# Second layer's gates: projection at the head of the chunk, one running sum over 512 frames, VectorE's part in four pieces

## The chip, the cores and the metric

The kernel runs on the 8 cores of one Trainium2 chip, each core with one of the 8 prompt streams and one of the 8 sample streams; the cores exchange nothing. The time is the device time in microseconds of the slowest core.

## What is computed

Two layers, each with a norm ahead and a norm behind and a residual sum. The first is a pooling mixer and a chunk-band attention; the change leaves its computation alone. The second is an mLSTM in its chunkwise form with four heads. What matters here is how its gates are used (per head, b the running sum of the log forget gate over a chunk, ig the input gate):

```python
lf = log_sigmoid(gates[..., ML_HEADS:])
b = cumsum(lf)                        # within a chunk
dmat = where(causal, b[t] - b[s] + ig[s], -inf)
inter = b + m                         # m: running stabiliser
m_t = maximum(inter, max(dmat))
a = exp(inter - m_t)
s = einsum(q, k) * exp(dmat - m_t)
h = (a * (C @ q) + s @ v) / maximum(|a * (n @ q) + sum(s)|, exp(-m_t))
m_new = maximum(b[-1] + m, max(b[-1] - b + ig))
C_new = exp(b[-1] + m - m_new) * C + (v * exp(b[-1] - b + ig - m_new)) @ k
```

## The kernel before

Each engine runs its own list of steps; the lists come from one order that `plan` and `l1_order` write out ahead of time. A step is a tuple such as ("k", c, 0), and every engine that has a part in it does that part at that place in its queue. Engines meet through semaphores (`S[...].at(...)` is waited for, `.tick(...)` raises it). A queue is in order: an instruction that waits holds up all that stand behind it.

The second layer goes over the 4096 prompt frames in 32 chunks of 128 frames and then over the 32 sample frames (chunk "s"). `chunk(n)` writes the order of chunk n. It mixes the dense projections of chunk n (k, q, v, o, z: two halves each, 512 columns a half), the recurrence of chunk n-1 (S: scores; ro: readout; ln, ln2, hc: the norm over a head; upd 0 to 7: update of the state Cf; outm, outT) and the output projection "out" of chunk n-2.

- On TensorE ("PE") the projections are L1568 and L1547 (q), the output projection L1578, S L1600, ro L1610 and L1615, upd L1623.
- On VectorE ("DVE") each upd has L1940, which adds the product in PSUM (pN, two banks) to Cf; upd n may start on TensorE when L1940 of upd n-2 has read that bank. wv (L1867, L1870) is the value times its gate factor, ln is L1902 to L1918, y (L1953) scales the output projection, zg is L1876 and L1880.
- On ScalarE ("ACT") L1665 copies k and q out of PSUM, L1704 is the tanh of o and z, L1736 the copy of the state (cb), L1747 hc, L1757 the square of the output projection ahead of y.

Projections, S, and the gate steps take PSUM banks from a ring of four, `banks.ring`, in the order of the steps: a step waits until the step four places before it in the ring has been read out. `DENSE` steps also count down `later`: `after(n, step)` puts a step behind the n-th next dense step.

The gates of four chunks (a tile of 512 frames) are computed at once, in every fourth chunk (n = 3, 7, ..., 27, and in 31 for "s"), for the tile that follows. "gate" (L1558) projects 32 small matmuls into one bank. "g1" takes ig out (L1804, DVE) and computes the negated log forget gate (L1712 Exp and L1715 Ln on ACT, with a table load). "g2" is the work on 4 partitions x 512: running sums per chunk (L1814, four scans), c = ig + sum (L1824), its maximum per chunk (L1826), the stabiliser m over the four chunks (L1828), the maxima Mt (L1831), dd (L1833), Mt subtracted from both halves of AC (L1836, two instructions), and on ACT the exponentials of dd (L1721) and AC (L1722). "gT" builds ddg (L1842, DVE) and transposes on TensorE (L1588, L1590); "g4" copies the result to gsb (L1857), which wv, ln, cb and upd of the next four chunks read. The order is:

```python
if kind == "gate" and s[1] != 0:
    for n, name in ((1, "g1"), (2, "g2"), (8, "gT"), (9, "g4")):
        after(n, (name, s[1]))
```

So g1 stands behind the second q, g2 behind the first v, gT behind the second o, g4 behind the second z. For tile 0 the order is written out in the body of `l1_order`, beside the last steps of the first layer.

## Time and profile before

| | us |
|---|---|
| median of 2 runs | 1625.77 (1618.3 and 1633.24) |
| the profiled execution's own time | 1624.2 |
| its span (slowest core, core 4) | 1622.7 |
| span of the other cores | 1598.6 to 1614.5 |
| PE busy in the span | 1446.7 (89%) |
| DVE busy | 929.8 (57%) |
| ACT busy | 828.8 (51%) |
| POOL busy | 286.6 (18%) |

The second layer takes the span from about 720 us on. Rows of the timeline give the start in the span, the duration, engine, line of the kernel, operation, output<-inputs, and in brackets how long the engine stood idle before and what ended that. Rows of windows give the stretch, its length, busy time and (x instructions) of each engine, then the granted TensorE clock (PEclk, 1.00 is full speed, 2.4 GHz; 0.50 is the lower level, 1.2 GHz), the share of the DMA engines and GB/s. Rows of waits say who waited for whom: total us, times, longest.

### The profile page before, as it was taken

How to read it: one execution, taken by the hardware profiler on the slowest of the kernel's cores; microseconds unless marked ns; L12 is line 12 of the kernel's file. 1: busy time of each engine (PE TensorE's matmuls, PEld its weight loads, DVE VectorE, ACT ScalarE, POOL GpSimd, SP SyncE). 2: the span in 40 equal slices, each digit the busy share in tenths (PEclk: the TensorE clock that was granted, in tenths of full speed). 3: DMA queues.
4: the chain of work that ended last, by engine and by line, in shares of the span. 5: the costliest groups of instructions: out<-in, count | busy, mean ns of one | idle time of the engine just before them, and what ended most of it. 6: DMA issues, size and time to landing. Idle time of an engine off the chain costs nothing.

```text
span 1622.7 us, 32140 instructions; the slowest of 8 cores (1598.6 to 1622.7 us)
## 1 busy us (share of the span) xinstructions
PE 1446.7 (89%) x10021; PEld 775.8 (48%) x10167; DVE 929.8 (57%) x2165; ACT 828.8 (51%) x1403; POOL 286.6 (18%) x551
## 2 busy tenths in 40 slices
PE   4789988999999988668899999999999999999973
PEld 2234444444444444324555556555555555555531
DVE  2546554655554555545566756667566665666652
ACT  3346555665646555443445555555555555544521
POOL 2303313231313131120111111111111111101000
PEclk9899999999999999788999999999999999999996
DMA  9747574847565648973424244243433434222122
GB/s 195 116 85 140 122 147 96 188 107 172 109 157 105 162 77 169 271 217 95 106 65 114 79 103 104 73 103 87 105 81 96 100 77 108 66 61 78 54 80 74
DMA packets 206807, 184.42 MB, mean 114 GB/s; under 512 B 160877, under 2 KB 172421, under 8 KB 205874
## 3 DMA queue, kind: packets, MB, share of 16 engines
q1 hardware_dynamic: 186498, 147.55, 35.7%
q0 software_dynamic: 20144, 34.81, 12.6%
q8 instruction: 86, 1.41, 0.4%
q14 instruction: 79, 0.65, 0.2%
HBM read 128.82 MB, written 50.79 MB: 111 GB/s over the span
## 4 chain that ended last, share of the span: by engine, by line
PE 69%; DMA 12%; DVE 6%; issue 6%; ACT 5%; SPq 1%; POOL 0%; DVEq 0%; ACTq 0%; POOLq 0%
PE pD L1568 25%; PE pD L731 12%; PE pD L1547 7%; PE pD L1578 6%; PE pD L746 6%; DMA mixedT<-att 4%; PE pD L739 3%; PE pN L1623 2%; DMA W<-w0in 2%; PE pS L794 2%; DMA xr<-xp 2%; PE pS L1610 2%; PE pN L808 1%; DMA x1d<-xq 1%; DMA W<-h 1%
## 5 line engine op out<-in xcount | busy, mean ns | idle before, releaser
L1568 PE MATMUL pD<-W,hTa 128*128 128x512 bf16 (+1 forms) x1113 | 265.6, 386 | 2.3 <-issue 0.2
L731 PE MATMUL pD<-W 128*128 128x512 bf16 x1000 | 239.2, 388 | 16.2 <-DVE W L1129 13.0
L1568 PE MATMUL pD<-W,hTb 128*128 128x512 bf16 x927 | 226.1, 391 | 1.7
L1185 DVE TENSOR_TENSOR ex<-ex,E 128x512 bf16<-128x512 bf16 (+2 forms) x156 | 78.8, 505 | 189.9 <-ACT ex L959 189.5
L959 ACT ACTIVATE ex<-pS 128x1024 bf16<-128x1024 f32 (+3 forms) x156 | 154.2, 989 | 42.8 <-PE pS L794 40.4
L1568 PEld LDWEIGHTS pD<-W,hTa 128*128 128x128 bf16 (+1 forms) x1152 | 112.4, 99 | 125.7 <-issue 10.6
L731 PEld LDWEIGHTS pD<-W 128*128 128x128 bf16 x1024 | 97.2, 99 | 135.0 <-issue 33.1
L746 PE MATMUL pD<-W,mixedT 128*128 128x512 bf16 x493 | 124.8, 402 | 23.7 <-DMA mixedT<-att 18.1
L1568 PEld LDWEIGHTS pD<-W,hTb 128*128 128x128 bf16 x960 | 94.6, 100 | 104.8 <-issue 9.7
L739 PE MATMUL pD<-W 128*128 128x512 bf16 x522 | 128.4, 389 | 15.2 <-DVE W L1129 7.2
L1578 PE MATMUL pD<-W,outT 128*128 128x512 bf16 (+1 forms) x526 | 130.4, 393 | 10.5 <-DMA outT<-outm 6.2
L1940 DVE SCALAR_TENSOR_TENSOR Cf<-Cf,gsb,pN 128x257 f32<-128x257 f32 x256 | 112.0, 479 | 42.5 <-PE pN L1623 41.5
L1997 POOL TENSOR_TENSOR ln<-ln,nhalf 128x2 f32<-128x2 f32 (+1 forms) x66 | 46.0, 697 | 488.1 <-DVE ln L1918 488.1
L1757 ACT ACTIVATE junk<-pD 128x512 bf16<-128x512 f32 (+1 forms) x66 | 39.2, 594 | 150.7 <-PE pD L1578 150.0
L746 PEld LDWEIGHTS pD<-W,mixedT 128*128 128x128 bf16 x512 | 49.1, 102 | 87.6 <-issue 41.0
L739 PEld LDWEIGHTS pD<-W 128*128 128x128 bf16 x544 | 50.1, 99 | 77.9 <-issue 27.9
L1578 PEld LDWEIGHTS pD<-W,outT 128*128 128x128 bf16 (+1 forms) x528 | 52.7, 100 | 70.2 <-issue 18.7
L1736 ACT ACTIVATE Cb<-Cf,gsb 128x514 bf16<-128x514 f32 x128 | 85.0, 717 | 0.0
L1747 ACT ACTIVATE hc<-pS,ln 128x256 f32<-128x256 f32 (+1 forms) x132 | 67.2, 561 | 34.8 <-DVE ln L1924 34.8
L1704 ACT ACTIVATE to<-pD 128x512 f32<-128x512 f32 (+1 forms) x66 | 39.4, 597 | 87.1 <-PE pD L1568 82.8
L1867 DVE TENSOR_TENSOR wv<-pD,gsb 128x512 bf16<-128x512 f32 (+1 forms) x66 | 45.6, 692 | 64.4 <-PE pD L1568 64.4
L808 PEld LDWEIGHTS pN<-Vr,ex 128*128 128x128 bf16 x1200 | 58.6, 100 | 48.9 <-issue 17.9
(200 smaller groups left out, 2240.2 us busy)
## 6 DMA issues: line engine op xcount, KB each, us to landing
xr<-xp SPq DMA_DIRECT2D x32, 512.0 KB, 5.5
xq<-xp SPq DMA_DIRECT2D x32, 512.0 KB, 6.2
x1d<-xq SPq DMA_DIRECT2D x32, 512.0 KB, 4.1
...
```

What stands on the lines that cost most here:

```text
L731: i = e.matmul(out=out, lhsT=w[:, kc, c * 128:(c + 1) * 128], rhs=rhs[:, kc, :], start=kc == 0, stop=kc == 7)
L739: i = e.matmul(out=bank(key)[0:nt, :], lhsT=lhs[:, kc, :], rhs=w[:, kc, :], start=kc == 0, stop=kc == 7)
L746: i = e.matmul(out=bank(key)[0:nt, :], lhsT=chunk(kc), rhs=W[:, 3, kc, hf * 512:(hf + 1) * 512], start=kc == 0, stop=kc == 7)
L808: t = e.matmul(out=pN[:, hh, i * 65:(i + 1) * 65], lhsT=ex[:, b, hh, i * 128:(i + 1) * 128], rhs=Vr[:, blk, 2 * hp + hh, :], start=j == 0 ...
L959: e.activation(out=ex[:, b, :, c0:512], in_=pS[:, :, c0:512], func=AF.Exp, scale=0.125).then_inc(*S["a_exp"].tick(s[1:]))
L1185: e.tensor_tensor(out=x, in0=x, in1=t, op=ALU.mult).then_inc(*S["v_PT"].tick(s[1:]))
L1547: i = e.matmul(out=ring(s)[:, f4 * 128:f4 * 128 + nt], lhsT=w1("q")[:, kc, fc * 128:(fc + 1) * 128], rhs=hT1(c)[:, kc, 0:nt], start=kc == ...
L1568: i = e.matmul(out=ring(s)[0:nt, :], lhsT=hT1(c)[:, kc, 0:nt], rhs=w[:, kc, :], start=kc == 0, stop=kc == 7)
L1578: i = e.matmul(out=ring(s)[0:nt, :], lhsT=outT[:, kc, 0:nt], rhs=w[:, kc, :], start=kc == 0, stop=kc == 7)
L1736: e.activation(out=Cb[:, sl2(c), hh, :, :], in_=CF(c)[:, hh, :, :], func=AF.Copy, scale=gsb[:, par(tile_of(c)), k:k + 1]).then_inc(*S["a_C ...
L1747: i = e.activation(out=hc[0:nt, hh * 256:(hh + 1) * 256], in_=pS[0:nt, b, 0:256], func=AF.Identity, scale=ln[0:nt, 3, hh:hh + 1], bias=ln[ ...
L1940: e.scalar_tensor_tensor(out=CF(c)[:, hh, cc, :], in0=CF(c)[:, hh, cc, :], scalar=gsb[:, par(tile_of(c)), k:k + 1], in1=pN[:, cc, 0:257], ...
```

## The change

"gate" moves from the middle of the chunk to its head, ahead of the first k, and "g1" behind the first k. The running sum of the forget gate is one scan over the tile's 512 frames and no longer starts anew in each chunk; m is kept relative to that sum, so a per-tile maximum scan over the four chunk maxima gives the stabiliser, and the sum's last value is taken off only once per tile. The maximum is not subtracted on VectorE any more: its negative Mn is the bias of the exponentials, one per chunk. VectorE's part of the old g2 becomes four steps with places of their own: gs (sum), gc (c), gm (maxima, Mn, m, dd), gd (ddg). ScalarE's part is ge, between the two halves of the output projection. gT moves to behind upd 7, and g4 to behind the second o. The stabiliser's tile `mall` gets a row of its own for the sample, so its load waits for nothing.

```diff
@@ -406,10 +406,7 @@
         order.append((1, s))
         if kind in DENSE:
             passed()
-        if kind == "gate" and s[1] != 0:
-            for n, name in ((1, "g1"), (2, "g2"), (8, "gT"), (9, "g4")):
-                after(n, (name, s[1]))
-        elif kind == "k" and s[2] == 1:
+        if kind == "k" and s[2] == 1:
             after(1, ("kT", s[1]))
         elif kind == "z":
             after(1, ("zg", s[1], s[2]))
...
@@ -428,9 +425,12 @@
 
     def chunk(n):
         c = CHUNKS[n]
-        gate = [("gate", tile_of(CHUNKS[n + 1]))] if n + 1 < len(CHUNKS) and n % 4 == 3 else []
+        nxt = [tile_of(CHUNKS[n + 1])] if n + 1 < len(CHUNKS) and n % 4 == 3 else []
+
+        def gates(*names):
+            return [(x, r) for r in nxt for x in names]
         out = [("xq", CHUNKS[n - 2]), ("out", CHUNKS[n - 2], 0), ("out", CHUNKS[n - 2], 1)] if n >= 2 else []
-        seq = [("k", c, 0)]
+        seq = gates("gate") + [("k", c, 0)] + gates("g1")
         seq += have(n - 1, ("S",))
         seq += have(n + 5, ("sq",))
         seq += [("k", c, 1)]
...
@@ -439,20 +439,24 @@
         seq += have(n - 1, ("ro", 0), ("ln", 0))
         seq += have(n + 5, ("h",)) + have(n + 7, ("ld",))
         seq += [("q", c, 0)]
-        seq += gate
         seq += have(n - 1, ("ln2", 0), ("hc", 0))
         seq += have(n - 1, ("upd", 0), ("upd", 1))
         seq += [("q", c, 1)]
         seq += have(n - 1, ("upd", 2), ("upd", 3))
+        seq += gates("gs")
         seq += [("v", c, 0)]
         if c == "s":
             seq += [("cin", 0), ("cin", 1), ("cin", 2)]
         seq += have(n, ("cb", 0)) + have(n, ("cb", 1)) if c != "s" else []
+        seq += gates("gc")
         seq += [("v", c, 1)]
         if c == "s":
             seq += [("cin", 3), ("cin", 4)]
+        seq += gates("gm")
         seq += out[:2]
+        seq += gates("ge")
         seq += have(n - 1, ("ro", 1), ("ln", 1))
+        seq += gates("gd")
         seq += out[2:]
         seq += have(n - 1, ("ln2", 1))
         seq += [("o", c, 0)]
...
@@ -460,7 +464,9 @@
         seq += have(n - 1, ("upd", 4), ("upd", 5))
         seq += [("z", c, 0)]
         seq += have(n - 1, ("upd", 6), ("upd", 7))
+        seq += gates("gT")
         seq += [("o", c, 1)]
+        seq += gates("g4")
         seq += have(n, ("cb", 2)) + have(n, ("cb", 3)) if c != "s" else have(n, *[("cb", hh) for hh in range(4)])
         seq += have(n - 1, ("outm",)) + have(n - 1, ("outT",))
         seq += [("z", c, 1)]
...
@@ -500,11 +506,13 @@
     yield
     put(("g1", 0))
     yield
-    put(("g2", 0))
+    for s in ("gs", "gc", "gm", "ge"):
+        put((s, 0))
     put(("ws", "z"))
     yield
     put(("o", 0, 0))
     prepare(5)
+    put(("gd", 0))
     put(("z", 0, 0))
     put(("gT", 0))
     put(("ws", "v"))
...
@@ -1460,8 +1468,8 @@
             tz = sb("tz", [128, 2, 512], F32, st1)
             AC = sb("AC", [4, 2, 512], F32, st1)
             Bt = sb("Bt", [4, 512], F32, st1)
-            mall = sb("mall", [4, 2, 5], F32, st1)
-            Mt = sb("Mt", [4, 4], F32, st1)
+            mall = sb("mall", [4, 3, 6], F32, st1)
+            Mn = sb("Mn", [4, 4], F32, st1)
             gmx = sb("gmx", [4, 4], F32, st1)
             dd = sb("dd", [4, 4], F32, st1)
             ddg = sb("ddg", [4, 4, 4], F32, st1)
...
@@ -1713,13 +1724,16 @@
                         emptied(("gate", r), S["a_m"], "e", r)
                         q.wait_ge(*S["a_m"].now())
                         e.activation(out=Bt[:, 0:n], in_=Bt[:, 0:n], func=AF.Ln, bias=1.0, scale=1.0).then_inc(*S["a_m"].tick("sp", r))
-                    elif kind == "g2":
+                    elif kind == "ge":
                         r = s[1]
-                        n = 512 if r != "s" else NS
-                        nch = len(tile_chunks(r))
-                        q.wait_ge(*S["v_m"].at("sub", r))
+                        cs = tile_chunks(r)
+                        nch, nt = len(cs), rows_of(cs[0])
+                        q.wait_ge(*S["v_m"].at("dd", r))
                         e.activation(out=dd[:, 0:nch], in_=dd[:, 0:nch], func=AF.Exp).then_inc(*S["a_m"].tick("dd", r))
-                        e.activation(out=AC[:, :, 0:n], in_=AC[:, :, 0:n], func=AF.Exp).then_inc(*S["a_m"].tick("ac", r))
+                        for j in range(nch):
+                            x = AC[:, :, j * nt:(j + 1) * nt]
+                            i = e.activation(out=x, in_=x, func=AF.Exp, bias=Mn[:, j:j + 1], scale=1.0)
+                        i.then_inc(*S["a_m"].tick("ac", r))
                     elif kind == "cb":
                         c, hh = s[1:]
                         if c == "s":
...
@@ -1803,42 +1817,43 @@
                             q.wait_ge(*S["pe_S"].at("gT", tile_before(r)))
                         e.tensor_scalar(out=AC[:, 0, 0:n], in0=ring(("gate", r))[32:36, 0:n], scalar1=bgc[32:36, :], scalar2=None,
                                         op0=ALU.add).then_inc(*S["v_m"].tick("ig", r))
-                    elif kind == "g2":
+                    elif kind == "gs":
+                        r = s[1]
+                        n = 512 if r != "s" else NS
+                        q.wait_ge(*S["a_m"].at("sp", r))
+                        e.tensor_tensor_scan(out=AC[:, 1, 0:n], data0=ones4[:, 0:1].to_broadcast([4, n]), data1=Bt[:, 0:n], initial=0.0,
+                                             op0=ALU.mult, op1=ALU.add).then_inc(*S["v_m"].tick("bc", r))
+                    elif kind == "gc":
+                        r = s[1]
+                        n = 512 if r != "s" else NS
+                        q.wait_ge(*S["v_m"].at("bc", r))
+                        e.tensor_tensor(out=AC[:, 0, 0:n], in0=AC[:, 0, 0:n], in1=AC[:, 1, 0:n], op=ALU.add).then_inc(*S["v_m"].tick("c", r))
+                    elif kind == "gm":
                         r = s[1]
                         cs = tile_chunks(r)
                         nch, nt = len(cs), rows_of(cs[0])
                         n = nch * nt
-                        m0 = par(r)
-                        q.wait_ge(*S["a_m"].at("sp", r))
-                        for j in range(nch):
-                            i = e.tensor_tensor_scan(out=AC[:, 1, j * nt:(j + 1) * nt], data0=ones4[:, 0:nt], data1=Bt[:, j * nt:(j + 1) * nt], initial=0.0,
-                                                     op0=ALU.mult, op1=ALU.add)
-                        i.then_inc(*S["v_m"].tick("bc", r))
+                        m = mall[:, m_row(r), :]
                         if r == "s":
                             q.wait_ge(*S["d_sm"].at("sm"))
                         else:
                             q.wait_ge(*S["g_set"].at("m"))
-                            if r:
-                                e.tensor_copy(out=mall[:, m0, 0:1], in_=mall[:, 1 - m0, 4:5]).then_inc(*S["v_m"].tick("m0", r))
-                        q.wait_ge(*S["v_m"].now())
-                        e.tensor_tensor(out=AC[:, 0, 0:n], in0=AC[:, 0, 0:n], in1=AC[:, 1, 0:n], op=ALU.add).then_inc(*S["v_m"].tick("c", r))
-                        q.wait_ge(*S["v_m"].now())
+                        q.wait_ge(*S["v_m"].at("c", r))
                         e.tensor_reduce(out=gmx[:, 0:nch], in_=AC[:, 0, 0:n].rearrange("p (j t) -> p j t", t=nt), axis=AX.X, op=ALU.max).then_inc(*S["v_m"].tick("gmax", r))
                         q.wait_ge(*S["v_m"].now())
-                        e.tensor_tensor_scan(out=mall[:, m0, 1:1 + nch], data0=gmx[:, 0:nch], data1=AC[:, 1, 0:n].rearrange("p (j t) -> p j t", t=nt)[:, :, nt - 1],
-                                             initial=mall[:, m0, 0:1], op0=ALU.max, op1=ALU.subtract).then_inc(*S["v_m"].tick("m", r))
+                        e.tensor_tensor_scan(out=m[:, 1:1 + nch], data0=gmx[:, 0:nch], data1=gmx[:, 0:nch], initial=m[:, 0:1], op0=ALU.max,
+                                             op1=ALU.max).then_inc(*S["v_m"].tick("M", r))
                         q.wait_ge(*S["v_m"].now())
-                        e.tensor_tensor(out=Mt[:, 0:nch], in0=gmx[:, 0:nch], in1=mall[:, m0, 0:nch], op=ALU.max).then_inc(*S["v_m"].tick("M", r))
-                        q.wait_ge(*S["v_m"].now())
-                        e.tensor_tensor(out=dd[:, 0:nch], in0=mall[:, m0, 0:nch], in1=Mt[:, 0:nch], op=ALU.subtract)
-                        for a in range(2):
-                            x = AC[:, a, 0:n].rearrange("p (j t) -> p j t", t=nt)
-                            i = e.tensor_tensor(out=x, in0=x, in1=Mt[:, 0:nch].unsqueeze(2).to_broadcast([4, nch, nt]), op=ALU.subtract)
-                        i.then_inc(*S["v_m"].tick("sub", r))
-                    elif kind == "gT":
+                        e.tensor_scalar(out=Mn[:, 0:nch], in0=m[:, 1:1 + nch], scalar1=-1.0, scalar2=None, op0=ALU.mult)
+                        last = m[:, 5:6] if r == "s" else mall[:, 1 - m_row(r), 0:1]
+                        e.tensor_tensor(out=last, in0=m[:, nch:nch + 1], in1=AC[:, 1, n - 1:n], op=ALU.subtract).then_inc(*S["v_m"].tick("m", r))
+                        e.tensor_tensor(out=dd[:, 0:nch], in0=m[:, 0:nch], in1=m[:, 1:1 + nch], op=ALU.subtract).then_inc(*S["v_m"].tick("dd", r))
+                    elif kind == "gd":
                         r = s[1]
                         nch = len(tile_chunks(r))
                         q.wait_ge(*S["a_m"].at("dd", r))
+                        if tile_before(r) is not None:
+                            q.wait_ge(*S["pe_S"].at("gT", tile_before(r)))
                         e.tensor_tensor(out=ddg[:, 0:nch, :], in0=dd[:, 0:nch].unsqueeze(2).to_broadcast([4, nch, 4]),
                                         in1=identf[0:4, 0:4].unsqueeze(1).to_broadcast([4, nch, 4]), op=ALU.mult).then_inc(*S["v_m"].tick("ddg", r))
                     elif kind == "g4":
```

Besides, `m_row` picks the row of `mall`, and the loads and stores of `mall` name the new places.

**VectorE, chunk 3**, from the first v's wv to the second's (AC, Bt, mall, Mt, gmx, dd are the gate tiles; wv the gated value; the list names scans SCALAR_TENSOR_TENSOR). Before:

```order
L1867 TENSOR_TENSOR wv<-pD,gsb 128x2x256
L1870 CAST wv<-gsb 128x2
L1814 SCALAR_TENSOR_TENSOR AC<-ones,Bt 4x128 x4
L1822 COPY mall<-mall 4x1
L1824 TENSOR_TENSOR AC<-AC 4x512
L1826 TENSOR_REDUCE gmx<-AC 4x4
L1828 SCALAR_TENSOR_TENSOR mall<-gmx,mall,AC 4x4
L1831 TENSOR_TENSOR Mt<-gmx,mall 4x4
L1833 TENSOR_TENSOR dd<-mall,Mt 4x4
L1836 TENSOR_TENSOR AC<-AC,Mt 4x512 x2
L1867 TENSOR_TENSOR wv<-pD,gsb 128x2x256
L1870 CAST wv<-gsb 128x2
```

Now, from Cf of upd 0 to 3 on:

```order
L1955 SCALAR_TENSOR_TENSOR Cf<-Cf,gsb,pN 128x257 x4
L1824 SCALAR_TENSOR_TENSOR AC<-ones,Bt 4x512
L1882 TENSOR_TENSOR wv<-pD,gsb 128x2x256
L1885 CAST wv<-gsb 128x2
L1830 TENSOR_TENSOR AC<-AC 4x512
L1882 TENSOR_TENSOR wv<-pD,gsb 128x2x256
L1885 CAST wv<-gsb 128x2
L1842 TENSOR_REDUCE gmx<-AC 4x4
L1844 SCALAR_TENSOR_TENSOR mall<-gmx,mall 4x4
L1847 TENSOR_SCALAR Mn<-mall 4x4
L1849 TENSOR_TENSOR mall<-mall,AC 4x1
L1850 TENSOR_TENSOR dd<-mall 4x4
```

All of the gate work, twelve instructions, stood between the two wv; now one scan stands ahead of the first wv, the addition between the two, and the reduction with four small ones behind the second.

**TensorE, the head of chunk 3** (L1558 before and L1569 now is the gate's projection with Wg; S is kT against qT). Before:

```order
L1568 MATMUL pD<-W,hTa 128x512 x16
L1568 MATMUL pD<-W,hTb 128x512 x8
L1600 MATMUL pD<-qT,kT 128x128 x8
L1568 MATMUL pD<-W,hTb 128x512 x8
L1610 MATMUL pS<-Cb,qT 128x257 x4
L1615 MATMUL pS<-wv,St 128x257 x2
L1547 MATMUL pD<-hTb,W 128x128 x32
L1558 MATMUL pD<-hTb,Wg 36x128 x16
L1558 MATMUL pD<-hTa,Wg 36x128 x16
```

Now:

```order
L1579 MATMUL pD<-W,hTa 128x512 x16
L1569 MATMUL pD<-hTb,Wg 36x128 x16
L1569 MATMUL pD<-hTa,Wg 36x128 x16
L1579 MATMUL pD<-W,hTb 128x512 x8
L1611 MATMUL pD<-qT,kT 128x128 x8
L1579 MATMUL pD<-W,hTb 128x512 x8
L1621 MATMUL pS<-Cb,qT 128x257 x4
L1626 MATMUL pS<-wv,St 128x257 x2
L1558 MATMUL pD<-hTb,W 128x128 x32
```

The projection of the gates has moved from behind the first q to ahead of the first k.

**ScalarE, chunk 3**, from the second q's copy to the first o's tanh. Before:

```order
L1665 ACTIVATE qT<-pD 128x512
L1712 ACTIVATE Bt<-pD,c_t 4x512
L1715 ACTIVATE Bt<-Bt 4x512
L1721 ACTIVATE dd<-dd 4x4
L1722 ACTIVATE AC<-AC 4x1024
L1736 ACTIVATE Cb<-Cf,gsb 128x514 x2
L1757 ACTIVATE junk,pms<-pD 128x512 x2
L1704 ACTIVATE to<-pD 128x512
```

Now, where Exp and Ln on Bt already stand behind the first k's copy:

```order
L1761 ACTIVATE hc<-pS,ln 128x256 x2
L1676 ACTIVATE qT<-pD 128x512
L1750 ACTIVATE Cb<-Cf,gsb 128x514 x2
L1771 ACTIVATE junk,pms<-pD 128x512
L1732 ACTIVATE dd<-dd 4x4
L1735 ACTIVATE AC<-AC,Mn 4x2x128 x4
L1771 ACTIVATE junk,pms<-pD 128x512
L1715 ACTIVATE to<-pD 128x512
```

The exponentials have moved from ahead of Cb to between the two squares (junk) of the output projection, and are four on 4 x 2 x 128.

## Rows read from the trace of the kernel before

**Rows 1.** Cores: us from first to last instruction, mean granted clock.
```profile
core 4: 1622.7 us, clock 0.949
```

**Rows 2.** Windows: chunks 3 to 27; chunks 3, 4, 7, 15, "s".
```profile
799.87:1445.73 645.86, 625.52 (x4540) 366.21 (x4594) 417.05 (x1131) 346.75 (x617) 79.20 (x175) 0.98 0.37 91
799.87:831.99 32.12, 29.87 (x213) 17.37 (x214) 20.58 (x58) 17.40 (x29) 3.19 (x7) 0.89 0.34 83
831.99:855.90 23.91, 23.63 (x170) 13.81 (x172) 15.03 (x41) 12.49 (x23) 3.15 (x7) 1.00 0.33 89
903.73:932.66 28.93, 26.67 (x214) 16.23 (x214) 20.58 (x57) 17.40 (x29) 3.19 (x7) 1.00 0.32 83
1108.26:1138.72 30.46, 28.20 (x214) 16.60 (x215) 20.61 (x57) 17.40 (x29) 3.19 (x7) 0.94 0.34 87
1542.16:1569.22 27.06, 24.85 (x181) 13.11 (x182) 15.97 (x44) 7.50 (x17) 2.34 (x5) 0.94 0.27 76
```

**Rows 3.** Waits, whole second layer: total, times, longest.
```profile
PE pD L1588 <- DVE ddg L1842: 10.9, 1, 10.9
```

**Rows 4.** Waits, chunks 3 to 27: total, times, longest.
```profile
PE pN L1623 <- DVE Cf L1940: 14.4, 8, 2.0
```

**Rows 5.** Timeline, chunk 3 (with gates): start, duration, engine, line.
```profile
810.00 1.28 ACT L1715 ACT_TABLE_LOAD   x1
...
812.02 1.36 DVE L1814 TENSOR_TENSOR_SCAN AC<-ones,Bt 4x128 f32<-4x128 f32 x4 [0.53 <-ACT Bt L1715]
...
813.53 0.68 DVE L1824 TENSOR_TENSOR AC<-AC 4x512 f32<-4x512 f32 x1
...
814.31 0.67 DVE L1826 TENSOR_REDUCE gmx<-AC 4x4 f32<-4x512 f32 x1
...
815.75 1.27 DVE L1836 TENSOR_TENSOR AC<-AC,Mt 4x512 f32<-4x512 f32 x2
...
817.62 0.14 DVE L1902 COPY ln<-pS 128x2 f32<-128x2 f32 x1
...
820.23 0.69 DVE L1953 TENSOR_TENSOR ysb<-pD,gpost_t 128x512 f32<-128x512 f32 x1 [0.81 <-ACT junk L1757]
...
821.55 0.86 DVE L1940 SCALAR_TENSOR_TENSOR Cf<-Cf,gsb,pN 128x257 f32<-128x257 f32 x2
...
822.17 0.66 PE L1623 MATMUL pN<-wv,ktok 128*128 128x257 bf16 x2 [2.03 <-DVE Cf L1940]
```

**Rows 6.** Timeline, chunk 4 (without gates).
```profile
832.25 0.60 ACT L1665 ACTIVATE ktok<-pD 128x512 bf16<-128x512 f32 x1 [1.16 <-PE pD L1568]
...
834.84 1.95 PE L1547 MATMUL pD<-hTb,W 128*128 128x128 bf16 x32
...
841.31 0.69 DVE L1867 TENSOR_TENSOR wv<-pD,gsb 128x512 bf16<-128x512 f32 x1 [1.24 <-PE pD L1568]
...
842.97 0.69 DVE L1867 TENSOR_TENSOR wv<-pD,gsb 128x512 bf16<-128x512 f32 x1 [0.89 <-PE pD L1568]
...
845.44 0.16 DVE L1902 COPY ln<-pS 128x2 f32<-128x2 f32 x1 [1.70 <-PE pS L1615]
...
849.01 0.87 DVE L1940 SCALAR_TENSOR_TENSOR Cf<-Cf,gsb,pN 128x257 f32<-128x257 f32 x2
...
850.50 0.39 PE L1623 MATMUL pN<-wv,ktok 128*128 128x257 bf16 x2
```

**Rows 7.** Windows of 4 us, PE alone: PEclk, DMA share, GB/s last.
```profile
820.00:824.00 4.00, 1.85 (x8) 0.94 0.01 2
824.00:828.00 4.00, 4.00 (x17) 0.50 0.34 135
```

**Rows 8.** Instructions by line: min/median/max ns, first and last start.
```profile
L1814 DVE TENSOR_TENSOR_SCAN AC<-ones,Bt x33: 206/386/414, 709.6 to 1527.5; 4x128 f32<-4x128 f32 x32, 4x32 f32<-4x32 f32 x1
...
L1722 ACT ACTIVATE AC<-AC x9: 238/1040/1040, 714.8 to 1529.5; 4x1024 f32<-4x1024 f32 x8, 4x64 f32<-4x64 f32 x1
```

**Rows 9.** The same of one line more.
```profile
L1712 ACT ACTIVATE Bt<-pD,c_t x9: 263/663/679, 703.9 to 1525.3; 4x512 f32<-4x512 f32 x8, 4x32 f32<-4x32 f32 x1
```

7 lines of the change are left out of this document (4 added, 3 removed).

## The prediction

> **What bounds the kernel.** I read the page first (which engine is full, where the granted clock dips), then the windows of the second layer cut at each S of TensorE, so that one window is one chunk, then the waits of TensorE, then the timelines of a chunk with gates and of the next one without, side by side. In the second layer TensorE is nearly always at work. A chunk without gates takes 23.91 us, 23.63 of them busy, at a granted clock of 1.00 [rows 2]: TensorE bounds it, and nothing that another engine saves there is worth anything. The chunks with gates are another thing. They take 32.12, 28.93 or 30.46 us [rows 2], and two things are in the difference that are not work.
>
> First a wait. In chunks 3 to 27 TensorE waits 14.4 us for L1940, Cf: seven times 2.03 or 2.04 us, once in each chunk with gates, and one of 0.2 [rows 4]. In chunk 3 upd 6 starts at 822.17 after 2.03 us of nothing [rows 5]. Why Cf is late can be followed on VectorE. In chunk 4, which has no gates, VectorE is idle for 1.24 us ahead of the first wv, 0.89 ahead of the second and 1.70 ahead of ln, and Cf of upd 4 starts at 849.01, so that its 0.87 us end well before upd 6 at 850.50 [rows 6]. In chunk 3 the gate work stands in one block from 812.02 to 817.0; ln starts only at 817.62 [rows 5], behind the second wv that the block has held up. ScalarE is held up too: its exponentials wait for that block, so the square of the output projection is late, y waits 0.81 us more for it and starts at 820.23, Cf at 821.55 [rows 5]. TensorE has long run out of the z that covers it.
>
> Second the clock. The granted clock is 1.00 ahead of the wait and falls to 0.50 (1.2 GHz) after it: 0.94 in the 4 us that hold the wait, 0.50 in the next [rows 7], with TensorE busy all through. Chunk 7 has the same wait and keeps a mean clock of 1.00: it takes 28.93 us, where chunk 3 (clock 0.89) takes 32.12 and chunk 15 (0.94) takes 30.46 [rows 2]. So the half clock costs 3.2 us in a chunk like 3 and 1.5 in a chunk like 15, above the wait.
>
> **The change part by part.**
>
> *Projection moved to the head.* The same 32 small matmuls run in another place: 0. At the head it takes a ring bank. It is read there by L1804 and Exp; q's first half, four places on, needs that bank. In chunk 4, q starts at 834.84 and the copy of k ends at 832.85 [rows 6]; Exp, 0.66 us [rows 9], now stands right behind that copy, done at about 833.6. The cover is 1.2 us. If it were gone, each microsecond would be seven in the time. Behind Exp stand the table load (1.28 us [rows 5]) and Ln, 2.6 us in all ahead of the square of x, k's second copy, h, hc and q's copies. None is wanted soon: k is transposed for the next chunk's S, h for a chunk five places on, hc has until the second readout, which stands behind the v halves.
>
> *The sum in one scan.* Four scans of 128 take 1.36 us [rows 5]. By 206 ns at 32 elements and 386 at 128 [rows 8], 1.88 ns each, one of 512 is 206 + 480 x 1.88 = 1.11 us. Bounds: 0.94 (four times the slope times 128, without the fixed part) to 1.36. It has the 1.24 us gap ahead of the first wv. Ln is done by 836, so it does not wait.
>
> *The rest of VectorE's part.* The addition is 0.68 us [rows 5], in the gap of 0.89. Reduction, scan and two small instructions took from 814.31 to 815.75, 1.44 us [rows 5]; now there is one small instruction more, at least 0.05 and at most 0.2 us: 1.5 to 1.65, in the gap of 1.70. The subtractions (1.27 us [rows 5]) are gone. So each piece fits the gap that it is put in, by 0.13, 0.2 and 0.05 to 0.2 us. ddg, 0.16 us, goes from behind Cf to ahead of y. A piece that overruns by a little holds up ln, and Cf of upd 4 has its own slack: its first instruction ends at 849.5, 1.0 us ahead of upd 6 [rows 6]. The misfit of all pieces together may be 0.8 us before TensorE waits at all.
>
> *Four exponentials with a bias.* ScalarE: by 238 ns at 64 elements and 1040 at 1024 [rows 8], 0.84 ns each, one of 256 is 0.40 us, four are 1.6, against 1.04. With what Exp with a bias takes over that line (0.66 us for 512 [rows 9], against 238 + 448 x 0.84 = 0.61) it is 1.8. They stand between the squares of the two out halves; the second square would start about 0.3 us later than in chunk 4, inside the same slack. gT comes behind upd 7, after 850.5 on chunk 4's clock, and they end by 847.5. Cost on the path: 0, bounds 0 to 0.5 us a tile.
>
> *Moved gT and g4.* The same instructions on TensorE; both bring gsb earlier than it is wanted. 0.
>
> *Tile 0.* TensorE waits 10.9 us there for ddg [rows 3], but in VectorE's list ddg stands behind the residual sum of the first layer's last rows, which wait for their load, before and after the change. 0.
>
> **The sum.** The stretch of chunks 3 to 27 takes 645.86 us [rows 2]; less 18 plain chunks of 23.91, 430.4, the seven with gates take 215.5. Without wait and half clock such a chunk is chunk 7 less its wait, 28.93 - 2.06 (14.4 / 7) = 26.87 us. From below it is bounded by its busy time of 26.67, from above by a plain chunk plus the difference of busy time, 23.91 + 26.67 - 23.63 = 26.95 [rows 2]. I take 26.87: 188.1 for seven, 27.4 less. Bounds 26.8 and 28.8. The window of chunk "s" with its 27.06 us and clock 0.94 [rows 2] has no gates and stays.
>
> Against the profiled execution, 1624.2 us (span 1622.7 [rows 1]), that gives 1596.8; it stands 0.1% under the median of 1625.77, and from the median it gives 1598.4. I forecast 1598, 1.7% less.
>
> **Rivals.**
>
> *A part of the wait stays (16 in 100).* For it: the pieces fit with no more than 0.2 us each, and more instructions stand on ScalarE ahead of the second square. Against it: 0.8 us of slack behind them. If the fixed parts add up to 1.5 us more, TensorE waits 0.7 us a tile, 5 us in all: 1603. If the clock still falls after that short wait, six times by 1.5 to 3.2 us (13.0 in all: 215.5 less seven times 28.93), it is 1616. The Trainium skill speaks for this rival: "VectorE: DVE Perf Modes", on the trn2 errata, says that SBUF sources cost a fixed time in each instruction and advises tiles of 512 or more; by it four exponentials on 256 pay it four times where one paid once. The trace agrees (four times 0.40 against 1.04 us).
>
> *The half clock stays though the wait goes (6 in 100).* If the many small matmuls of gate and gT lowered it, only the 14.4 us of waits would go: 1611. Against it: chunk 7 has the same matmuls at 1.00 [rows 2], and the fall in chunk 3 follows the wait directly [rows 7]. The Trainium skill, "TensorE: Matmul & The Clock Gate", on psum-queue depth-cycling, says that frequent short idles between groups of matmuls can make the clock swing without a long one; by it the losses could outlive the wait. No run here shows it yet, and the plain chunks at 1.00 speak against it.
>
> *No change (7 in 100).* ScalarE might release Cf as late as before because ge waits for gm: then y moves with it and the 2 us stay, 1620 to 1626.
>
> *Slower (3 in 100).* q's first half waits for the gate's bank at the head. It decides from 1.2 us of delay on, and is slower than before only where wait and clock loss there exceed 27.4 / 7 = 3.9 us a tile: if Exp were held up by a table load and the square of x (1.28 + 1.25 us), the wait would be 1.3, with the clock's 3.2 at worst 4.5: 1630. Nothing in the lists puts them ahead of Exp.
>
> **How the numbers follow.** The forecast has 68 in 100, by itself 1590 to 1604: the two runs of before lie 0.9% apart, and that spread of an execution, about 7 us each way, is wider than the bounds of the sum. The range 1588 to 1611 takes in the first rival's milder half and the clock rival. Faster by over 2%, about what a measurement of this kernel can tell from no change, needs 32.5 us, 5 us more than the sum; within the forecast case the runs' spread gives that about one time in three or four: 20 in 100. Slower by over 2% needs the last rival at a higher price than I can find: 1 to 2 in 100. Same: 78.
>
> **What would show it.** Right: no TensorE wait for Cf in chunks 3 to 27; chunks with gates of 26.7 to 27.0 us at clock 1.00; VectorE's last Cf half (upd 4) ahead of upd 6; plain chunks still 23.91. Wrong: a new wait of q or k at the head, on Exp or L1804's successor; a clock under 1.00 in chunks with gates without a wait; the second y waiting for ScalarE; a scan of 512 much over 1.24 us.

## The result and the profile after

| | before | after |
|---|---|---|
| median of all runs | 1620.44 us (10 runs) | 1601.32 us (11 runs) |
| mean of the runs compared | 1622.0 (10 runs) | 1598.9 (8 runs) |
| ratio of these means, 95% interval | | 0.9857 [0.9827, 0.9888] |
| the profiled execution's own time | 1624.2 | 1600.97 |
| its span (slowest core) | 1622.7 (core 4) | 1599.4 (core 6) |
| PE busy, DVE busy, ACT busy | 1446.7, 929.8, 828.8 | 1442.7, 919.6, 830.3 |

In three of the eleven executions after (1617 to 1705 us) the cores of one die ran at a lower granted clock than the others; the ratio leaves these out. The kernel is 1.4% faster, by less than 2%, but the whole interval lies below 1. 1598 was forecast; the median of all eleven is 1601.3, the mean of the eight compared 1598.9. The forecast's own ratio, 1598.4 / 1625.77 = 0.983, lies at the interval's lower end.

The slowest core of the profiled execution (us from first to last instruction, mean granted clock; answers to [rows 1]; the others took 1581.8 to 1596.1):

```profile
core 6: 1599.4 us, clock 0.961
```

TensorE's windows in the kernel after, cut at S as in [rows 2] (stretch, length, busy, granted clock, DMA share, GB/s). In order: the stretch from S of chunk 2 to S of chunk 28; the part of it from S of chunk 4; a chunk without gates (4); chunk 6, which now ends with the projection of the gates; chunk 3; chunk 3 up to upd 4, and from there on; the last prompt chunk's window with the work on "s":

```profile
770.33:1423.02 652.69, 642.03 (x4767) 0.99 0.37 94
828.25:1423.02 594.77, 588.88 (x4381) 1.00 0.38 94
828.25:852.16 23.91, 23.79 (x173) 1.00 0.39 100
876.07:901.98 25.91, 25.79 (x206) 1.00 0.46 100
803.02:828.25 25.23, 24.76 (x183) 1.00 0.33 87
803.02:819.98 16.96, 16.49 (x138) 1.00 0.40 97
819.98:828.25 8.27, 8.27 (x47) 1.00 0.17 66
1519.91:1546.99 27.08, 25.03 (x183) 0.94 0.31 77
```

The same windows of the kernel before: the two long stretches, and chunk 7 up to upd 4 and from there on:

```profile
769.06:1445.73 676.67, 651.93 (x4710) 0.97 0.37 91
831.99:1445.73 613.74, 595.65 (x4328) 0.98 0.37 91
903.73:921.89 18.16, 18.11 (x168) 1.00 0.43 103
921.89:932.66 10.77, 8.56 (x47) 1.00 0.13 51
```

Since the projection of the gates now stands ahead of S, it falls into the window of the chunk before: the plain 23.91 us become 25.91 there. So a chunk with gates costs 25.91 + 25.23 - 23.91 = 27.23 us, against 28.93 to 32.12 [rows 2]. The first pair of stretches holds all seven, and is 676.67 - 652.69 = 24.0 us shorter. The stretch from S of chunk 4 to S of chunk 28 holds six, at clock 1.00 throughout: it is 19.0 shorter, and the experiments are compared on it, since the start of the second layer moves by some 20 us from core to core and from execution to execution. The clock falls in none of the 56 chunks with gates (seven on each of 8 cores); before it fell in 50 of them. The last window, 27.08 at 0.94, is as it was [rows 2].

The waits of TensorE in the kernel after, chunks 3 to 27 (answers to [rows 4]: 14.4 us, 8 times), and the wait for ddg of tile 0 (answers to [rows 3]):

```profile
PE pN L1634 <- DVE Cf L1955: 3.4, 9, 0.7
...
PE pD L1599 <- DVE ddg L1857: 10.8, 1, 10.8
```

The timeline of chunk 3 after (start, duration, engine, line; answers to [rows 5]):

```profile
803.78 0.66 ACT L1723 ACTIVATE Bt<-pD,c_t 4x512 f32<-4x512 f32 x1
804.52 1.28 ACT L1726 ACT_TABLE_LOAD   x1
...
805.81 0.63 ACT L1726 ACTIVATE Bt<-Bt 4x512 f32<-4x512 f32 x1
...
806.35 1.04 ACT L1689 ACTIVATE junk<-xr 128x1024 bf16<-128x1024 f32 x1
...
808.01 0.58 POOL L2006 TENSOR_TENSOR rs<-ms,nhalf 128x1 f32<-128x1 f32 x1
808.56 0.70 POOL L2012 TENSOR_TENSOR ln<-ln,nhalf 128x2 f32<-128x2 f32 x1
...
809.36 0.16 DVE L1939 SCALAR_TENSOR_TENSOR ln<-mv,ln 128x2 f32<-128x2 f32 x1 [1.34 <-POOL ln L2012]
809.54 0.88 DVE L1955 SCALAR_TENSOR_TENSOR Cf<-Cf,gsb,pN 128x257 f32<-128x257 f32 x2
...
810.17 0.66 PE L1634 MATMUL pN<-wv,ktok 128*128 128x257 bf16 x2 [0.35 <-DVE Cf L1955]
...
811.41 1.21 DVE L1824 TENSOR_TENSOR_SCAN AC<-ones,Bt 4x512 f32<-4x512 f32 x1
812.67 0.70 DVE L1882 TENSOR_TENSOR wv<-pD,gsb 128x512 bf16<-128x512 f32 x1
...
814.40 0.69 DVE L1882 TENSOR_TENSOR wv<-pD,gsb 128x512 bf16<-128x512 f32 x1 [0.38 <-PE pD L1579]
...
815.07 0.67 DVE L1842 TENSOR_REDUCE gmx<-AC 4x4 f32<-4x512 f32 x1
...
816.31 0.14 DVE L1850 TENSOR_TENSOR dd<-mall 4x4 f32<-4x4 f32 x1
...
816.85 1.69 ACT L1735 ACTIVATE AC<-AC,Mn 4x256 f32<-4x256 f32 x4
816.86 0.16 DVE L1917 COPY ln<-pS 128x2 f32<-128x2 f32 x1 [0.41 <-PE pS L1626]
...
821.92 0.39 PE L1634 MATMUL pN<-wv,ktok 128*128 128x257 bf16 x2
```

The pieces lie in their gaps: the second wv still waits 0.38 us for TensorE after the addition, and ln 0.41 after the small ones. Upd 6 (821.92) waits for nothing. But there is a new wait, 0.35 us at upd 2 (810.17): it comes in all seven chunks with gates, and two more of the nine waits stand in chunks without gates. It can be followed back by eye. Exp, table load and Ln now stand ahead of the square of x; GpSimd therefore computes rs, the factor of x's norm, at 808.01, just ahead of the power that ln2 needs; that starts at 808.56, ln2 waits 1.34 us for it where a chunk without gates waits 0.95, and Cf of upd 0 is late by as much.

### The profile page after: what moved, and what is told of

Same layout as the page of the kernel before. It is cut to its first block, busy times and chain, and to the rows that moved or that the text cites. A ratio compares the mean times of both kernels' runs of the same rounds, so it can differ in the third digit from the quotient of the medians.

```text
span 1599.4 us, 32260 instructions; the slowest of 8 cores (1581.8 to 1599.4 us)
## 1 busy us (share of the span) xinstructions
PE 1442.7 (90%) x10167; PEld 770.7 (48%) x10167; DVE 919.6 (57%) x2125; ACT 830.3 (52%) x1427; POOL 285.9 (18%) x551
## 3 DMA queue, kind: packets, MB, share of 16 engines
q8 instruction: 86, 1.41, 0.4%
## 4 chain that ended last, share of the span: by engine, by line
PE 70%; DMA 13%; DVE 6%; issue 5%; ACT 4%; POOL 1%; SPq 1%; DVEq 0%; ACTq 0%; POOLq 0%
PE pD L1579 28%; PE pD L739 11%; PE pD L1589 7%; PE pD L754 5%; PE pD L1558 5%; DMA mixedT<-att 4%; DMA W<-h 3%; PE pD L747 2%; PE pN L1634 2%; DMA W<-w0in 2%; DMA xr<-xp 2%; PE pS L802 2%; PE pS L1621 2%; PE pN L816 1%; DMA xq<-xp 1%
## 5 line engine op out<-in xcount | busy, mean ns | idle before, releaser
L1579 PE MATMUL pD<-W,hTa 128*128 128x512 bf16 (+1 forms) x1152 | 270.2, 385 | 0.6 <-DVE ysb L1104 0.6
L739 PE MATMUL pD<-W 128*128 128x512 bf16 x1024 | 241.0, 387 | 12.2 <-DVE W L1137 12.2
L1579 PE MATMUL pD<-W,hTb 128*128 128x512 bf16 x960 | 220.7, 379 | 0.0
L747 PE MATMUL pD<-W 128*128 128x512 bf16 x544 | 132.0, 390 | 14.0 <-DMA W<-h 10.6
L1771 ACT ACTIVATE junk<-pD 128x512 bf16<-128x512 f32 (+1 forms) x66 | 39.4, 597 | 174.7 <-PE pD L1589 174.5
L903 ACT ACTIVATE junk<-pD 128x512 bf16<-128x512 f32 (+1 forms) x66 | 39.4, 597 | 86.5 <-PE pD L754 85.2
```

Of the source, the lines that this page charges most:

```text
L739: i = e.matmul(out=out, lhsT=w[:, kc, c * 128:(c + 1) * 128], rhs=rhs[:, kc, :], start=kc == 0, stop=kc == 7)
L747: i = e.matmul(out=bank(key)[0:nt, :], lhsT=lhs[:, kc, :], rhs=w[:, kc, :], start=kc == 0, stop=kc == 7)
L1579: i = e.matmul(out=ring(s)[0:nt, :], lhsT=hT1(c)[:, kc, 0:nt], rhs=w[:, kc, :], start=kc == 0, stop=kc == 7)
```

## The experiments

What a kernel is worth is read from the ratio and from its stretch S of chunk 4 to S of chunk 28 (before 613.74, after 594.77). "Falls" counts chunks, over all 8 cores, in which the granted clock went to its lower level. Kernels with unused maxima compute them besides on constants; the outputs don't use them.

**1. The head alone.** The kernel before, with only the gate's projection at the head; g2, gT and g4 stay in their old places.

```diff
-            for n, name in ((1, "g1"), (2, "g2"), (8, "gT"), (9, "g4")):
+            for n, name in ((1, "g1"), (5, "g2"), (11, "gT"), (12, "g4")):
...
-        seq = [("k", c, 0)]
+        seq = gate + [("k", c, 0)]
...
-        seq += gate
```

> The kernel before with only the projection of the gates and g1 at the head of the chunk; g2, gT and g4 stay where they were, with the old arithmetic. Theory (the wait for Cf comes from VectorE's block of about 5 us between the two wv): the block is still there, TensorE still waits about 2 us for Cf at upd 6 in each of the seven chunks with gates and the clock still falls after it; to that comes the new wait of 0.35 us at upd 2 that the changed kernel shows. Time 0 to 4 us over before, ratio 1.000 to 1.003. Rival (the head position is what brings the gain, since ScalarE has Exp, table load and Ln done early): the wait at upd 6 goes to under 0.5 us and the time falls by 15 us or more.

Measured: ratio 0.994 [0.992, 0.996]. A gain had not been expected; that missed. The window of its stretch; then, from the timeline of chunk 3, its scans and its wait at upd 6:

```profile
824.46:1429.68 605.22, 590.97 (x4382) 1.00 0.38 92
```

```profile
807.68 1.35 DVE L1813 TENSOR_TENSOR_SCAN AC<-ones,Bt 4x128 f32<-4x128 f32 x4
...
817.82 0.66 PE L1622 MATMUL pN<-wv,ktok 128*128 128x257 bf16 x2 [1.40 <-DVE Cf L1939]
```

The scans no longer wait 0.53 us for Ln [rows 5], so the block ends earlier and the wait shrinks to 1.40 us. After a wait of 1.40 the clock stayed at 1.00 in all 56 chunks: 0 falls, where 2.04 had brought 50. So 8.5 of the 19.0 us of this stretch come with the head alone, though it also brings the 0.35 at upd 2. By these figures all of it is the clock's: a chunk costs 27.10 us and 2.00 in the chunk ahead of it, 29.1 in all, no less than the 28.93 of chunk 7 of before, at 1.00 [rows 2].

**2. One block.** The kernel after, its four steps together again behind the first v.

```diff
         seq += [("v", c, 0)]
+        seq += gates("gs", "gc", "gm", "ge")
```

> The changed kernel with gs, gc, gm and ge together behind the first v, ahead of cb: new arithmetic (one scan, no subtractions, bias in the exponentials), but VectorE's part in one block. Theory (the place counts, not only the sum of the work): the block is 3.3 us instead of 5.0, ScalarE stands behind it with 1.9 us of exponentials and the two cb ahead of the first square; Cf of upd 4 comes at about 0.8 us after its time and TensorE waits 0.7 to 1.3 us per chunk with gates, with the clock falling after some of these: 5 to 20 us over the changed kernel, ratio to before 0.989 to 0.998. Rival (the cheaper arithmetic alone suffices): no wait at upd 6, ratio as the changed kernel's 0.986.

Measured: 0.9907 [0.9864, 0.995], stretch 603.20 on the slowest core, which has the one fall of this kernel in it, and 601.2 to 601.5 on the other seven; chunk 26.32 us against 25.23: the places are worth 1.1 us a tile. The wait and what made it:

```profile
808.21 1.69 ACT L1732 ACTIVATE AC<-AC,Mn 4x256 f32<-4x256 f32 x4
...
811.86 0.69 DVE L1965 TENSOR_TENSOR ysb<-pD,gpost_t 128x512 f32<-128x512 f32 x1 [1.35 <-ACT junk L1768]
...
813.80 0.66 PE L1631 MATMUL pN<-wv,ktok 128*128 128x257 bf16 x2 [0.54 <-DVE Cf L1952]
```

VectorE's block is short enough here (804.52 to 808.0); y waits 1.35 us for ScalarE, which runs its exponentials ahead of Cb and the squares. No run moved ScalarE's step alone, so how the 1.1 us divide between its place and those of VectorE's steps is open. One fall in 56, in chunk 11 of one core, behind waits of 0.70 and 0.54; the other seven cores have the same waits in that chunk and keep 1.00.

**3. The projection in its old place.** The kernel after, "gate" and "g1" back behind the first and the second q.

```diff
-        seq = gates("gate") + [("k", c, 0)] + gates("g1")
+        seq = [("k", c, 0)]
...
         seq += [("q", c, 0)]
+        seq += gates("gate")
...
         seq += [("q", c, 1)]
+        seq += gates("g1")
```

> The changed kernel with the projection of the gates and g1 back behind the first and the second q. Theory: Ln then ends at about 12 us into the chunk, just when gs wants it; gs waits for ScalarE for some 0.5 to 1 us and holds up the first wv, the rest still fits into gaps, so that TensorE waits 0 to 0.5 us at upd 6; the 0.35 us wait at upd 2 goes, since the square of x is no longer late. Time within 3 us of the changed kernel, ratio 0.984 to 0.989. Rival (the head place is needed): the wait at upd 6 comes back with 1 us or more, and the clock falls: ratio 0.993 or more.

Measured: 0.9827 [0.9794, 0.986], stretch 595.23 at clock 1.00. Timeline of chunk 3, and the window from its S up to upd 4:

```profile
800.47 1.21 DVE L1826 TENSOR_TENSOR_SCAN AC<-ones,Bt 4x512 f32<-4x512 f32 x1 [2.19 <-ACT Bt L1728]
...
808.96 0.66 PE L1636 MATMUL pN<-wv,ktok 128*128 128x257 bf16 x2 [0.38 <-DVE Cf L1957]
```

```profile
788.32:806.48 18.16, 18.11 (x169) 1.00 0.45 102
```

The sum waits 2.19 us for Ln and yet only 0.38 reaches upd 6; upd 2 does not wait. A chunk costs 27.36 us, with nothing in the chunk ahead of it, against 27.23 of the kernel after. The head is not needed once the block is split.

**4. Ln later.** The kernel after, with table load and Ln as a step "gl" of their own behind h, ahead of the first q.

```diff
+        seq += gates("gl")
         seq += [("q", c, 0)]
...
-                        q.wait_ge(*S["a_m"].now())
+                    elif kind == "gl":
+                        q.wait_ge(*S["a_m"].at("e", r))
```

> The changed kernel with Ln and its table load (1.9 us of ScalarE) moved from right behind Exp to behind h, ahead of the first q's copy. Theory (the new wait of 0.35 us at upd 2 comes about on GpSimd: the square of x is late by ScalarE's gate work, so that the power for h stands in front of the power for ln, which makes ln2 and Cf of upd 0 late): the power for ln starts 0.4 us earlier, the wait at upd 2 is gone in the seven chunks with gates, 2.5 us less in all, ratio to before 0.984, to the changed kernel 0.9985. Rival (VectorE is late by L1818 and St at the head): the wait stays at 0.35 us.

> The changed kernel with Ln and its table load behind h, once more for its time: 2.5 us less than the changed kernel in the stretch of chunks 3 to 27, ratio to before 0.983 to 0.986; no wait at upd 2 in the chunks with gates.

Measured: 0.9847 [0.9806, 0.9888], and the second time 0.9806 [0.9781, 0.9831]. The ratios of experiments 3 and 4 overlap; by the stretch, 592.41, this one is the shortest of all, 2.4 us under the kernel after. Its windows (the stretch; S of chunk 3 to upd 4; from there on 8.27 us, as in the kernel after) and its timeline:

```profile
819.49:1411.90 592.41, 588.64 (x4382) 1.00 0.39 94
794.66:811.22 16.56, 16.44 (x138) 1.00 0.44 99
```

```profile
797.64 0.58 POOL L2011 TENSOR_TENSOR rs<-ms,nhalf 128x1 f32<-128x1 f32 x1
...
799.53 1.28 ACT L1731 ACT_TABLE_LOAD   x1
799.80 0.70 POOL L2017 TENSOR_TENSOR ln<-ln,nhalf 128x2 f32<-128x2 f32 x1 [1.58 <-DVE ln L1938]
800.60 0.16 DVE L1944 SCALAR_TENSOR_TENSOR ln<-mv,ln 128x2 f32<-128x2 f32 x1 [0.95 <-POOL ln L2017]
...
801.41 0.66 PE L1636 MATMUL pN<-wv,ktok 128*128 128x257 bf16 x2
```

rs is done long before ln wants GpSimd, ln2 waits the plain 0.95 us, upd 2 not at all, and the chunk is 0.40 us shorter. That settles where the new wait came from.

**5. The kernel after once more.**

> The changed kernel itself beside the version with Ln later, on the same chip: ratio to before 0.986, seven waits of 0.35 us at upd 2.

Measured: 0.9859 [0.9821, 0.9896], stretch 594.7, the waits at upd 2 as before.

**6. Subtraction back on VectorE.** The maxima subtracted in gm, and one exponential on 4 x 1024 without a bias.

```diff
+                        for a in range(2):
+                            x = AC[:, a, 0:n].rearrange("p (j t) -> p j t", t=nt)
+                            i = e.tensor_tensor(out=x, in0=x, in1=m[:, 1:1 + nch].unsqueeze(2).to_broadcast([4, nch, nt]), op=ALU.subtract)
```

> The changed kernel with the maximum subtracted on VectorE again, in gm (two instructions of 0.64 us on 4 x 512), and one exponential without a bias. Theory (behind gm there is slack of 1.7 us of gap less 1.25 us of gm, and 0.8 to 1 us between Cf of upd 4 and upd 6): ln starts 0.8 us later, Cf of upd 4 by 0.2 to 0.8, TensorE does not wait at upd 6; ratio as the changed kernel's, 0.986. Rival (the slack is used up, and the bias is a needed part): TensorE waits 0.5 us or more per chunk with gates, the clock falls after some: 4 to 15 us over the changed kernel.

Measured: 0.986 [0.9799, 0.9922], stretch 596.42, chunk 25.49 against 25.23:

```profile
825.65 1.28 DVE L1852 TENSOR_TENSOR AC<-AC,mall 4x512 f32<-4x512 f32 x2
...
831.09 0.51 PE L1634 MATMUL pN<-wv,ktok 128*128 128x257 bf16 x2
```

1.28 us more on VectorE, no wait at upd 6 (831.09), 0.26 us in this chunk and 1.65 in the stretch: the bias contributes little.

**7. How much slack there is.** Unused maxima behind the first wv of chunks without gates: eight in each, then 2, 3, 4, 5, 6, 7 and 10.

```diff
         seq += [("v", c, 0)]
+        seq += [("fill", c, FILL.get(n, 0))]
...
+                            e.tensor_reduce(out=fl[:, 4 * x:4 * x + 4], in_=t, axis=AX.X, op=ALU.max)
```

> The changed kernel with eight maxima over 4 x 512 of constants (0.67 us each, 5.4 us, results unused) on VectorE behind the first wv in seven chunks that have no gates (5, 9, ... 29). Theory (a late Cf makes TensorE wait, and the wait makes the clock fall): TensorE waits about 2 us at upd 6 in these chunks and the granted clock falls to 0.50 after most of the waits, so that the chunks grow from 23.9 to 26 where it does not and to 27.5 or 29 where it does: 20 to 30 us over the changed kernel, ratio about 1.000 to 1.004. Rival (the small matmuls of gate and gT lower the clock): the same waits, but the clock stays at 1.00 in these chunks: 14 us over the changed kernel, ratio 0.993 to 0.996.

> The changed kernel with 2, 3, 4, 5, 6, 7 and 10 of the same unused maxima (0.67 us each) on VectorE behind the first wv in the chunks 5, 9, 13, 17, 21, 25 and 29. Theory: gaps of 0.89 and 1.70 us and a slack of 0.8 to 1.0 us take up about 3.4 us; so no wait at upd 6 with 2 to 4, about 0.0 to 0.4 us with 5, then 0.7 more for each, 3.3 us with 10. Rival (slack is smaller than the gaps add up to, as an instruction's start costs 0.1 us besides): a wait from 4 on, 0.5 us or more with 5.

Measured: with eight, ratio 0.9891 [0.9852, 0.993] and a wait of 0.75 (1.03 in chunk 9) where 2.0 was expected, at clock 1.00, so this run did not decide on the clock. Graded: no wait at upd 6 up to six, where one was expected from five on, 0.16 with seven, 1.93 with ten (0 falls in that chunk on 8 cores). The ten and the wait from the timeline, and the window of that chunk:

```profile
1466.92 6.01 DVE L1828 TENSOR_REDUCE fl<-c_t 4x4 f32<-4x512 f32 x10
...
1477.59 0.66 PE L1639 MATMUL pN<-wv,ktok 128*128 128x257 bf16 x2 [1.93 <-DVE Cf L1964]
```

```profile
1456.99:1483.29 26.30, 24.13 (x174) 1.00 0.22 61
```

Three maxima more, 3 x 0.59 = 1.77 us, brought 1.77 us more wait; so the slack of VectorE behind the first wv of a chunk without gates is 7 x 0.59 - 0.16 = 4.0 us. In a chunk with gates part of it is taken by the gates' own steps; what they leave comes out of experiment 8, where six maxima bring a wait of 1.52 and seven one of 2.11: 6 x 0.59 - 1.52 = 2.0 us.

**8. Which waits lower the clock.** First long waits in plain chunks (10 to 13 maxima, written as bf16, as f32 did not fit in SBUF); then waits in the chunks with gates (6 maxima in chunks 3, 11, 19, 27, 7 in the others); then the same waits with gT and g4 one place later, so that eight large matmuls stand between wait and gT (6 maxima in chunks 3 to 15, 7 in 19 to 27).

```diff
-        seq += gates("gT")
         seq += [("o", c, 1)]
-        seq += gates("g4")
+        seq += gates("gT")
```

> The changed kernel with 10, 11, 12, 10, 11, 12 and 13 of the unused maxima behind the first wv in the chunks 5, 9, 13, 17, 21, 25 and 29, which have no gates. Waits of TensorE at upd 6 of about 1.9, 2.5, 3.1, 1.9, 2.5, 3.1 and 3.7 us. Theory (the length of the wait alone decides on the clock): the clock falls behind nearly all waits of 2.5 us and more, and also behind those of 1.9, as it fell behind 55 of 56 waits of 1.5 and 2.1 us in the chunks with gates. Rival (a wait lowers the clock earlier where gT's small matmuls stand right behind it): no fall at 1.9 us as in the graded kernel, where 8 of 8 cores kept 1.00; falls only from 2.5 or 3.1 us on.

> The changed kernel with 6, 7, 6, 7, 6, 7 and 6 of the unused maxima behind the first wv in the chunks with gates (3, 7, ... 27). Waits of about 1.8 to 2.2 us with 6 and 2.4 to 2.8 with 7. Theory (length alone): the clock falls behind nearly all with 7 and stays or falls with 6 as the wait is under or over 2 us. Rival (together with the small matmuls): it falls behind all of them, those with 6 too, where a plain chunk with a wait of 1.9 us kept 1.00.

> The kernel of e9 with gT and g4 back behind the second o and the second z, as in the kernel before, and 6 of the unused maxima in the chunks 3, 7, 11, 15 and 7 in 19, 23, 27. Theory (length alone decides): waits of 1.5 us lower the clock behind nearly all again, chunks of 28.9 or 30.6 us. Rival (gT right behind the wait adds to it): with eight matmuls of 512 columns between wait and gT the waits of 1.5 us leave the clock at 1.00, chunks of about 27.1 to 27.3 us, as in the kernel with only the gate at the head (1.40 us, no fall in 56); the waits of 2.1 us lower it in most.

Measured, one profiled execution each:

| | wait at upd 6, us | falls |
|---|---|---|
| before, gT eight matmuls behind | 2.04 | 50 of 56 |
| experiment 1, same place | 1.40 | 0 of 56 |
| maxima, same place | 1.52 | 0 of 32 |
| maxima, same place | 2.11 to 2.43 | 14 of 24 |
| maxima, gT right behind | 1.52 to 1.88 | 31 of 32 |
| maxima, gT right behind | 2.11 | 24 of 24 |
| plain chunks, no gT | 1.93 to 2.04 | 6 of 64 |
| after | 0 | 0 of 56 |

The row of plain chunks includes the chunk with ten maxima of experiment 7. Its six falls all stand in chunk 9, with eleven maxima; chunk 21, with eleven too, had none. The waits of 2.5 to 3.7 us that were expected there did not come: with 11 to 13 maxima the wait at upd 6 stays at 2.04, and TensorE idles 0.33 to 1.5 us besides, four us earlier, ahead of a projection that waits for wv.

The wait in chunk 3 of the second of these kernels, and its windows (two of 1 us, then the chunk); the clock came back after 830 us:

```profile
823.04 0.66 PE L1639 MATMUL pN<-wv,ktok 128*128 128x257 bf16 x2 [1.52 <-DVE Cf L1964]
```

```profile
823.00:824.00 1.00, 0.73 (x4) 0.90 0.00 0
824.00:825.00 1.00, 1.00 (x10) 0.50 0.04 8
...
802.47:833.04 30.57, 28.36 (x183) 0.89 0.32 80
```

The same wait in chunk 3 of the third kernel, where gT is one place later, and its window:

```profile
817.21 0.66 PE L1639 MATMUL pN<-wv,ktok 128*128 128x257 bf16 x2 [1.52 <-DVE Cf L1964]
```

```profile
796.63:823.85 27.22, 25.12 (x183) 1.00 0.30 80
```

With gT right behind, the kernel gives the whole gain back: 1631.0 in its one run, beside 1624.66 of before. One place later its profiled execution took 1614.14, and that of the long waits in plain chunks 1614.81, beside a median of 1620.74 of before.

The length of a wait and what runs behind it do not decide alone. The wait of 1.94 us in chunk "s" has the same work behind it in every kernel here. It lowered the clock on all eight cores before and after, and on none in experiment 1, where that chunk takes 25.44 us for 27.06:

```profile
1526.71:1552.15 25.44, 23.39 (x183) 1.00 0.32 82
```

Over all 13 traces with this wait, 8 cores each, the clock fell 76 times in 104. In a core's record all changes of the clock lie on one raster of instants, and the cases separate without overlap by how long behind the last of these instants the wait began: in the 28 without a fall it was 2.15 to 3.10 us, in none of the 76 with one. Of the chunks with gates before, the six that kept 1.00 are in the same way the six whose wait began 1.41 to 1.72 us behind such an instant. This is a sorting of the traces; no run moved the moment on purpose. So a row of the table with few chunks is no rate. The waits of 1.52 us came at many different moments in both orders, and there what runs behind them makes the difference: 23 falls in 24 with gT right behind, none in 32 with eight large matmuls between.

## Why the prediction was right, and where it was off

*The wait at upd 6.* Right: seven waits of 2.04 us are gone, and with them every fall of the clock in these chunks. The forecast case came. That the mean of the runs compared, 1598.9, lies within 1 us of the forecast is luck: the two runs of before from which the forecast was taken, 1625.77, lay 3.7 us above the mean of ten, and the gain was put 3.4 us too high, 27.4 for 24.0. Two of the signs named beforehand missed: TensorE still waits for Cf nine times, and a chunk with gates costs 27.23 us, not 26.7 to 27.0.

*The price of the wait.* Mis-sized. The sum took a chunk "less its wait", 28.93 - 2.06. From upd 4 on, the chunk took 10.77 us before and 8.27 after: the wait of 2.04 cost 2.50. It holds up the second half of the pair too (upd 7 follows the second Cf: 0.66 for the pair at 822.17 in [rows 5], 0.39 at 821.92 after); the other 0.2 us were not taken apart. The 2.06 taken for the wait also had the eighth wait, of 0.2 us, in it. Ten maxima show the same: a wait of 1.93 lengthened the chunk by 26.30 - 23.91 = 2.39.

*The projection at the head: "0".* This step failed. Up to upd 4 the chunk took 18.16 us before and takes 16.96 + 2.00 = 18.96 now: 0.80 more. Half of it is the Exp, table load and Ln that were said to delay nothing ("None is wanted soon"): I listed ScalarE's successors and asked when each result is wanted, but did not follow the square of x on to GpSimd, where it stands in one queue with the power of ln. Experiment 4 takes back 0.40. The other half goes with the place itself: in experiment 3, with the gate in the middle of q, the same part takes 18.16 again. The reading of the rows is that the 1.9 us of gate matmuls there ran while VectorE and GpSimd worked at ln2, and so covered the late second Cf: the pair upd 2 and 3 takes 0.39 in chunk 7 of before and 0.66 in the kernel of experiment 4. That this is the whole of the second half was argued from the rows, and no run took it apart.

The two errors have opposite signs: 28.93 - 2.50 + 0.80 = 27.23, as measured, for the 26.87 of the sum (2.5 us over seven). The other 0.9 us of the gap between 27.4 forecast and 24.0 measured are three waits of 0.3: a second one at upd 2 of chunk 11 (0.70 in place of 0.35) and one each in two chunks without gates, where VectorE started its instruction 0.2 to 0.4 us late with nothing shown to wait for. The first and these two stand in experiment 4 as well, so Ln is not their cause, and they stay open.

*The scan of 512.* 1.11 us was estimated, 1.21 measured; the slope from 32 to 128 elements underrated it by a tenth. It had 1.24 us and just fits.

*The other pieces.* Reduction to dd took 1.38 us (815.07 to 816.45), 1.5 to 1.65 were expected; the exponentials 1.69 for 1.8. The second square comes 0.4 us later after S than in a chunk without gates (15.55 to 15.15), 0.35 of it from upd 2.

*"The misfit of all pieces together may be 0.8 us."* Too low: beyond the pieces a chunk with gates has 2.0 us left (experiment 7), and experiment 6 puts 1.28 us back without a wait at upd 6. I had counted the slack behind the last gap only. So the exact fit of each piece, on which the prediction spent most of its words, hardly mattered. In experiments 1 and 2, where part of the wait stays, the exponentials run ahead of Cb and the squares, and y waits 0.81 and 1.35 us for ScalarE. Splitting the steps let ScalarE's part stand behind the first square. That its place counts for more than those of VectorE's steps is read from these rows; no run shows it by itself.

*Part of the wait stays.* Did not come at upd 6. Its reason was true: four exponentials cost 1.69 us where one cost 1.04. The Trainium skill, "VectorE: DVE Perf Modes", on the trn2 errata, says that each instruction with an SBUF source pays a fixed time; the trace agrees (0.42 us for each of 256 elements against 1.04 for 1024). Nothing of it reached upd 6.

*The half clock stays.* Did not come, but the reasoning against it was too simple. "Chunk 7 has the same matmuls at 1.00" was taken as proof that gT's small matmuls have no part in it. That holds for the core shown; on cores 1, 5 and 6 the same chunk, with the same wait of 2.04, fell and took 30.43 to 30.53 us. The table of experiment 8 shows that these small matmuls have a part in it: right behind a wait of 1.52 us they bring the fall 23 times in 24 (with those of 1.88, 31 in 32), and eight large matmuls later not once in 32. A wait is needed all the same: in the chunks counted no fall came without one of 0.5 us or more. The change moved gT to right behind upd 7, the more dangerous place, and lost nothing by it only because no wait is left there. The Trainium skill, "TensorE: Matmul & The Clock Gate", psum-queue depth-cycling, says that frequent short idles between groups of matmuls can make the clock swing; here even single idles of 1.52 us, one in a chunk, were followed by falls.

*No change, and slower.* q never waited for the gate's bank. The wait in chunk "s" (1.93 us) and that of tile 0 (10.8) stayed, as said.
